# Later squares and norm per tile, more buffers for two transform steps, and weight casts spread out

### What does this kernel compute?

```python
z = rms_norm(h, norm_g) @ w_in
q, k, v, u, g = jnp.split(z, SPLITS, axis=-1)
...
a = window_attention(q, k, v, sink) @ w_attn_out
f = fourier_mix(u) @ w_fourier          # fft2 over the sequence and each group of 128 channels, real part
gates = jax.nn.sigmoid(g + b_gate)
merged = gates[..., :D_MODEL] * a + gates[..., D_MODEL:] * f
h = h + merged @ w_out
t = rms_norm(h, norm_g) @ w_up
h = h + jnp.square(jax.nn.relu(t)) @ w_down
```

### What was edited?

In each tile's turn ScalarE does the square sum of the tile two ahead after the copy of u, where it did it first; VectorE does the norm of the next tile after the sines and part of the transform's copies, where it did it first. FP[1] gets six buffers for its A step's input and four for its B step's, laid over the tiles' x buffers, so it waits for the last norm. Step C's output gets eight buffers for two. FP[0] loads its B input only when C's stores are done. The 16 casts of the up weights go from every third tile from 8 on to every fifth from 20 on. In the second block the load of Wout and the 16 casts of the down weights are issued three after each step of `first_mix`, where they were all issued ahead of it. A free slot follows each group of five B steps.

```diff
+    x_off = A.cur
...
-    souts = [A.alloc([128, 512], BF16) for _ in range(2)]
+    souts = [nc.alloc_sbuf_tensor_at("sout%d" % k, [128, 512], BF16, offset=F0.base + 1024 * k) for k in range(8)]
...
+    ucs_1 = [nc.alloc_sbuf_tensor_at("ux%d" % k, [128, 4, 512], BF16, offset=x_off + 4096 * k) for k in range(4)] + ucs
+    Yb_1 = Yb_p + [nc.alloc_sbuf_tensor_at("yx%d" % k, [128, KC_P, 512], BF16, offset=x_off + 8192 * k) for k in range(2)]
...
+            if s[0] == "B" and s[2] == 4:
+                slots_f.append(None)
...
-                    filled(e, H.key(H.last("A" if H is FS else "B")))
-                for j in range(2):
+                    e.wait_ge(S_xn.sem, S_xn.after(N - 1))
+                    filled(e, FP[0].key(FP[0].last("B")))
+                for j in range(len(F.ucs)):
                     load_u(F, j)
...
+                        if F is FP[0]:
+
+                            for d in range(8):
+                                stored(e, S_so, 19 - d)
-                        for q in range(2):
+                        for q in range(len(F.yb)):
                             load_y(F, q)
...
             for i in range(N + 2):
-                if i + 2 < N:
-                    statistics(i + 2)
                 if i < N:
                     half_transposed(i)
                 fourier(place.get((i, 0), []) + place.get((i, 1), []))
                 if 0 <= i - 1 < N:
                     copy_u(i - 1)
+
+                if i + 2 < N:
+                    statistics(i + 2)
                 fourier(place.get((i, 2), []))
...
             for i in range(N + 2):
-                if i + 1 < N:
-                    normalized(i + 1)
                 if i < N:
                     half_transposed(i)
                 fourier(place.get((i, 0), []))
...
-                fourier(place.get((i, 1), []) + place.get((i, 2), []))
+                fourier(place.get((i, 1), []))
+                if i + 1 < N:
+                    normalized(i + 1)
+                fourier(place.get((i, 2), []))
...
-                if 8 <= i < 56 and i % 3 == 2:
-                    cast_up((i - 8) // 3)
+                if 20 <= i < 100 and i % 5 == 0:
+                    cast_up((i - 20) // 5)
...
-                for kt in range(8):
-                    e.dma_start(out=Wout[:, kt, :], in_=w_out[kt * 128:(kt + 1) * 128, :]).then_inc(S_wout.sem, 16)
-                for k in range(16):
-                    e.dma_start(out=wdn_bf[k, :, :].rearrange("p (a b) -> p a b", b=1024),
-                                in_=w_dn[k, :, :].rearrange("p (a b) -> p a b", b=1024)).then_inc(S_wdn.sem, 16)
+                def load_late(k):
+                    if k < 8:
+                        e.dma_start(out=Wout[:, k, :], in_=w_out[k * 128:(k + 1) * 128, :]).then_inc(S_wout.sem, 16)
+                    elif k < 24:
+                        e.dma_start(out=wdn_bf[k - 8, :, :].rearrange("p (a b) -> p a b", b=1024),
+                                    in_=w_dn[k - 8, :, :].rearrange("p (a b) -> p a b", b=1024)).then_inc(S_wdn.sem, 16)
+
+
+                late = 0
                 for (what, j) in first_mix:
                     attention(0, what, j)
+                    for _ in range(3):
+                        load_late(late)
+                        late += 1
```

More of the change, by code:

```diff
@@ L317, in build_program @@
     S_uc, S_ya, S_ybs, S_ybp = slots("uc_in", 2), slots("ya_out", 3), slots("ybs_in", 2), slots("ybp_in", 2)
-    S_fo, S_so = slots("f_out", 2), slots("so_out", 2)
+    S_uc1, S_yb1 = slots("uc1_in", 6), slots("yb1_in", 4)
+    S_fo, S_so = slots("f_out", 2), slots("so_out", 8)
     S_xh, S_yo = slots("xh_in", 4), slots("y_out", 4)
@@ L379, in build_program, with __init__ @@
     class Fourier:
-        def __init__(self, tag, sq, na, nb, nbo, kc, fa, tb, yb, u_src, y_scr, c0, q0):
-            self.tag, self.sq, self.na, self.nb, self.nbo, self.fa, self.tb, self.yb = tag, sq, na, nb, nbo, fa, tb, yb
-            self.u_src, self.y_scr, self.c0, self.q0 = u_src, y_scr, c0, q0
+        def __init__(self, tag, sq, na, nb, nbo, kc, fa, tb, ucs, S_uc, c0, yb, S_yb, u_src, y_scr, y0):
+            self.tag, self.sq, self.na, self.nb, self.nbo, self.fa, self.tb = tag, sq, na, nb, nbo, fa, tb
+            self.ucs, self.S_uc, self.c0, self.yb, self.S_yb = ucs, S_uc, c0, yb, S_yb
+            self.u_src, self.y_scr, self.y0 = u_src, y_scr, y0
             self.ka = na // 2 + 1
@@ L403, in last @@
             return max(m for m, s in enumerate(self.steps) if s[0] == kind)
-    FS = Fourier("fs", 2, NA_S, NB_S, NBO_S, KC_S, fa_s, TB_s, Yb_s, u_s, y_s, 0, 0)
-    FP = [Fourier("fp%d" % s, s, NA_P, NB_P, NBO_P, KC_P, fa_p, TB_p, Yb_p, u_p[s], y_p[s],
-                  NB_S // 4 + s * (NB_P // 4), s * (1 - (2 - KA_P) // KC_P)) for s in range(2)]
+    FS = Fourier("fs", 2, NA_S, NB_S, NBO_S, KC_S, fa_s, TB_s, ucs, S_uc, 0, Yb_s, S_ybs, u_s, y_s, 0)
+    FP = [Fourier("fp0", 0, NA_P, NB_P, NBO_P, KC_P, fa_p, TB_p, ucs, S_uc, NB_S // 4, Yb_p, S_ybp, u_p[0], y_p[0],
+                  NB_S // 4),
+          Fourier("fp1", 1, NA_P, NB_P, NBO_P, KC_P, fa_p, TB_p, ucs_1, S_uc1, 0, Yb_1, S_yb1, u_p[1], y_p[1],
+                  NB_S // 4 + NB_P // 4)]
     order_f = [FS, FP[0], FP[1]]
@@ L450, in evacuate @@
         if kind == "A":
-            k = F.c0 + j // 4
+            k = F.y0 + j // 4
             if k >= 3:
@@ L474, in evacuate @@
             k = F.number[("C", j, g)] - F.number[("C", 0, 0)]
-            if k >= 2:
-                stored(e, S_so, k - 2)
+            if k >= 8:
+                stored(e, S_so, k - 8)
             rows = 128 if j < 4 else 4
-            dst, src = souts[k % 2][0:rows, :], b.tile[0:rows, :]
+            dst, src = souts[k % 8][0:rows, :], b.tile[0:rows, :]
         e.wait_ge(b.full, u + 1)
@@ L554, in fourier @@
                 if kind == "A":
-                    k = F.c0 + j // 4
+                    k, n_ = F.c0 + j // 4, len(F.ucs)
                     if j % 4 == 0:
-                        e.wait_ge(S_uc[k % 2].sem, S_uc[k % 2].after(k // 2))
-                    e.matmul(b.tile[0:2 * F.ka, :], lhsT=F.fa[0:F.na, 0:2 * F.ka], rhs=ucs[k % 2][0:F.na, j % 4, :],
+                        e.wait_ge(F.S_uc[k % n_].sem, F.S_uc[k % n_].after(k // n_))
+                    e.matmul(b.tile[0:2 * F.ka, :], lhsT=F.fa[0:F.na, 0:2 * F.ka], rhs=F.ucs[k % n_][0:F.na, j % 4, :],
                              start=True, stop=True).then_inc(b.full, 1)
@@ L563, in fourier @@
                         e.wait_ge(t_.sem, t_.after(0))
-                    k = F.q0 + j
+                    n_ = len(F.yb)
+                    yb, s_ = F.yb[j % n_], F.S_yb[j % n_]
                     if g == 0:
[L566 to L569, removed]
+                        e.wait_ge(s_.sem, s_.after(j // n_ if F.long else j // n_ * 2 + 1))
                     k0, n, rows = F.cuts[j], F.cuts[j + 1] - F.cuts[j], 128 if g < 4 else 4
@@ L577, in fourier @@
                             for ri in range(2):
-                                ins = e.matmul(out, lhsT=F.yb[k % 2][0:F.nb, 2 * i + ri, c0:c0 + rows],
+                                ins = e.matmul(out, lhsT=yb[0:F.nb, 2 * i + ri, c0:c0 + rows],
                                                rhs=F.tb[0:F.nb, k0 + i, ri, kind_, 0:h, :], start=(ri == 0), stop=(ri == 1))
                         else:
-                            ins = e.matmul(out, lhsT=F.yb[k % 2][0:2 * F.nb, i, c0:c0 + rows],
+                            ins = e.matmul(out, lhsT=yb[0:2 * F.nb, i, c0:c0 + rows],
                                            rhs=F.tb[0:2 * F.nb, k0 + i, kind_, 0:h, :], start=True, stop=True)
@@ L644, in load_u @@
             def load_u(F, j):
-                k = F.c0 + j
-                e.dma_start(out=ucs[k % 2][0:F.na, :, :].rearrange("p b c -> p (b c)"),
+                k, n_ = F.c0 + j, len(F.ucs)
+                e.dma_start(out=F.ucs[k % n_][0:F.na, :, :].rearrange("p b c -> p (b c)"),
                             in_=F.u_src.rearrange("(na nb) c -> na (nb c)", nb=F.nb)[:, j * 2048:(j + 1) * 2048]
-                            ).then_inc(S_uc[k % 2].sem, 16)
+                            ).then_inc(F.S_uc[k % n_].sem, 16)
             def load_y(F, j):
-                k, k0, n = F.q0 + j, F.cuts[j], F.cuts[j + 1] - F.cuts[j]
+                k0, n = F.cuts[j], F.cuts[j + 1] - F.cuts[j]
+                yb, s_ = F.yb[j % len(F.yb)], F.S_yb[j % len(F.yb)]
                 if F.long:
-                    e.dma_start(out=F.yb[k % 2][0:F.nb, 0:2 * n, :],
-                                in_=F.y_scr[2 * k0:2 * (k0 + n), :, :].rearrange("m b c -> b m c")
-                                ).then_inc(S_ybs[k % 2].sem, 16)
+                    e.dma_start(out=yb[0:F.nb, 0:2 * n, :], in_=F.y_scr[2 * k0:2 * (k0 + n), :, :].rearrange("m b c -> b m c")
+                                ).then_inc(s_.sem, 16)
                 else:
                     for ri in range(2):
```

(46 more changed lines are left out.)

### Where does the old version spend its time?

One profiled execution on the slowest core, in us unless ns is written; L12 is line 12 of the kernel. 1 busy time (PEld: TensorE's weight loads), 2 busy tenths in 40 slices (PEclk: granted clock), 3 DMA queues, 4 the chain that ended last, 5 costly groups with the idle time before them and its releaser, 6 DMA issues.

```text
span 3287.4 us, 49427 instructions; the slowest of 8 cores (3268.7 to 3287.4 us)
## 1 busy us (share of the span) xinstructions
PE 2779.6 (85%) x16357; PEld 1376.1 (42%) x16357; DVE 1357.4 (41%) x1906; ACT 1075.5 (33%) x2097; POOL 576.3 (18%) x665
## 2 busy tenths in 40 slices
PE   5866866756237999999999999999999999999998
PEld 4533444434103444444444444444444444444443
DVE  3654542324222525344352534445252434525242
ACT  3555542323222324232332413233241313324131
POOL 2531221223031212011111101111110111212000
PEclk9988877778558999999999999999999999999999
DMA  7799664365395342424344242433424243342413
GB/s 193 201 242 221 213 219 137 117 161 141 100 127 139 122 160 84 153 96 135 114 129 159 79 158 92 140 115 124 159 84 160 90 135 115 129 154 84 172 66 122
DMA packets 166594, 455.14 MB, mean 138 GB/s; under 512 B 34101, under 2 KB 60941, under 8 KB 165587
## 3 DMA queue, kind: packets, MB, share of 16 engines
q1 hardware_dynamic: 151423, 399.15, 37.3%
q0 software_dynamic: 14928, 52.84, 8.5%
HBM read 400.03 MB, written 96.72 MB: 151 GB/s over the span
## 4 chain that ended last, share of the span: by engine, by line
PE 66%; issue 2%; DVE 1%; another core or an unknown queue 1%; ACT 1%; POOL 1%; DMA 1%; DVEq 0%; POOLq 0%; SPq 0%; ACTq 0%
PE ps L1305 20%; PE ps L1291 18%; PE ps L1247 10%; PE ps L1272 5%; PE ps L1231 3%; PE ps L1261 3%; PE ps L1256 3%; PE ps L1204 2%; PE ps L1177 2%; DVE sb L1490 1%; PE ps L1197 1%; DMA sb<-V_scr 1%; PE ps L1213 0%; POOL mT L1587 0%
## 5 line engine op out<-in xcount | busy, mean ns | idle before, releaser
L1305 PE MATMUL ps<-sb,sb 128*128 128x512 bf16 x3072 | 666.9, 379 | 0.4
L1291 PE MATMUL ps<-sb,sb 128*128 128x512 bf16 x2688 | 618.4, 385 | 0.4 <-DMA sb<-wup_bf 0.4
L1305 PEld LDWEIGHTS ps<-sb,sb 128*128 128x128 bf16 x3072 | 299.7, 98 | 365.6 <-issue 5.9
L1291 PEld LDWEIGHTS ps<-sb,sb 128*128 128x128 bf16 x2688 | 264.6, 99 | 325.3 <-issue 21.3
L1497 DVE TENSOR_TENSOR sb<-ps,sb 128x512 f32<-128x512 f32 x192 | 132.6, 691 | 643.7 <-PE ps L1305 566.9
L1548 DVE TENSOR_TENSOR sb<-sb 128x512 bf16<-128x512 f32 x384 | 258.1, 700 | 283.0 <-ACT sb L1467 280.2
L1247 PE MATMUL ps<-sb,sb 128*128 128x512 bf16 x1536 | 349.5, 381 | 20.4 <-DMA sb<-xnT_scr 20.4
L1467 ACT ACTIVATE sb<-ps 128x512 f32<-128x512 f32 x384 | 225.5, 598 | 418.0 <-PE ps L1291 399.7
L1568 POOL TENSOR_TENSOR sb<-sb,sb 128x512 bf16<-128x512 bf16 x184 | 210.1, 1162 | 750.1 <-ACT sb L1417 750.1
L1587 POOL TENSOR_TENSOR mT<-sb,sb 128x512 bf16<-128x512 f32 x96 | 121.4, 1264 | 1141.1 <-DVE sb L1531 1141.1
L1531 DVE TENSOR_TENSOR sb<-ps,sb 128x512 f32<-128x512 f32 x192 | 131.7, 691 | 331.4 <-PE ps L1256 314.7
(11 more groups left out here) (115 smaller groups left out, 2750.6 us busy)
## 6 DMA issues: line engine op xcount, KB each, us to landing
sb<-wup_bf SPq DMA_DIRECT2D x192, 512.0 KB, 3.6
sb<-wdn_bf SPq DMA_DIRECT2D x192, 512.0 KB, 3.6
sb<-xsr SPq DMA_DIRECT2D x81, 512.0 KB, 7.6
sb<-xp SPq DMA_DIRECT2D x64, 512.0 KB, 6.7
yp<-sb SPq DMA_DIRECT2D x32, 512.0 KB, 2.7
xnT_scr<-sb SPq DMA_DIRECT2D x48, 256.0 KB, 7.0
sb<-xnT_scr SPq DMA_DIRECT2D x12, 1024.0 KB, 9.8
y_s<-sb SPq DMA_DIRECT2D x19, 440.0 KB
```

Of the source, the lines that this page charges most:

```text
L1291: ins = e.matmul(b.tile[:, :], lhsT=wups[j % 3][:, kt, (f % 2) * 128:(f % 2 + 1) * 128], rhs=xnT[st % 2][:, :, kt, :], start=(kt == 0), st ...
L1305: ins = e.matmul(b.tile[:, :], lhsT=actT[:, i * 4 + f, t * 128:(t + 1) * 128], rhs=wdns[j % 4][:, f, :], start=(i == 0 and f == 0), stop=( ...
```

### How fast was the old version?

| what | value |
|---|---|
| median of 3 runs | 3285.8 us (3284.1 to 3585.46) |
| profiled execution | 3288.96 us, span of the slowest core 3287.4 us |
| spans of the 8 cores | 3268.7 to 3287.4 us |
| TensorE matmuls busy | 2779.6 us, 85% of the span |
| VectorE / ScalarE / GpSimd busy | 1357.4 / 1075.5 / 576.3 us |
| DMA | 455.14 MB, mean 138 GB/s |
| chain that ended last | TensorE 66% of the span |

### Faster or slower?

New time over old: 0.9853, so faster.

The changed kernel takes 0.9853 of the time before (95% interval 0.9823 to 0.9883): 3238.7 us against 3287.0 us, a gain of 1.5%. In four of its six executions on record, the profiled one among them, the cores of one die ran at a lower granted clock, so the ratio takes the mean of the other two (3240.78 and 3236.63 us) against that of three such executions of the kernel before, and the trace is read on the undisturbed die, cores 4 to 7, of which core 4 is shown.

The account below looks back on a forecast made before the run. Transfers limit the tile stream and a long TensorE-bound part follows unchanged, so earlier savings should carry through. The terms 15 - 5 + 18 + 4 + 35 + 5 = 72 us give 3214 us, 8 times in 10 between 3165 and 3255 us.

Parts of the forecast that it names:

- Main cause: Second block's first attention: of 70 us of waits for V, xnT and fT, 45 us back, less 10 us for GpSimd.
- The failed step: First step of the tail's transform: six buffers instead of two bring a chunk from about 7.5 to 4 us, saving some 18 us.
- The tail's second step: Second step of the tail's transform: four buffers save some 4 us.
- The tiles: Stream of tiles, limited by transfers: fewer weight casts there and squares no longer ahead of the copies give back about 15 us.
- the casts' later cost: Up-weight casts moved later, where the DMA was said to have room: a charge of 5 us.
- Step C's buffers: Last step of the long transform: more room brings about 5 us.
- The way to the other side: Tiles: later squares and norm free x's buffers later; each of 99 tiles grows 0.8 us, kernel ends near 3295 us.

### Why was the prediction right, and where it was wrong?

The prediction was 3214 us, with 3165 to 3255 us as the range; the kernel took about 3239 us (3240.78 and 3236.63). The direction and the range held. The gain was 1.5% (interval 1.2 to 1.8%), which is within 2%: the prediction gave that a chance of 0.38, and 0.57 to a larger gain. It was about 48 us on the slowest core and 57 us in the mean of the cores, where 72 us were forecast.

**Main cause: the casts of the down weights, and the load of Wout with them, no longer stand in front of the second block's first loads. Right in mechanism, and near in size.** The forecast was that of 70 us of TensorE's waits for V, xnT (the rows for the gates) and fT (the transform's result) 45 us would come back, and that 10 us of GpSimd's time would be lost, 35 us net. With this part of the change alone the kernel took 0.9882 of the time before, and the stretch from the tail's end to the first product with Wao (attention's output weights) fell from 99.6 to 67.7 us, 32 us net; in the whole change it fell to 67.0 us. On core 4 these waits fell by 39 us, from 64.8 to 25.5 us, and what is left is the wait for V, whose load is issued some 17 us after the tail's last step in either kernel. The load of fT landed after 11.6 us instead of 80.2 us. GpSimd's share of the price was smaller than the 10 us feared: the first attention grew from 28.3 to 33.8 us. The Trainium skill, page DMA: Bandwidth & Descriptors, section Queues, rings and completion order, says that each DMA engine goes round the queues that have work for it, a packet at a time; the trace agrees in so far as the small loads did get through beside the casts, late, but no run here shows the turns themselves.

**The failed step: that six buffers would bring a chunk of the tail's transform to about 4 us and save some 18 us.** The tail is the transform of the second short sequence, which runs after the last tile; its first step multiplies u in six chunks, each loaded from DRAM. The prediction took the waits for these loads for a lack of buffers. With six buffers the first five chunks still came 6.8 us apart, and first to last went from 38.4 to 37.0 us: 1.4 us saved. The loads themselves were slow: while they were queued the DMA moved 51 GB/s at 12.8% of its 16 engines, the time of two, and at that rate a load of 344 KB takes 6.9 us. Cutting each load of 86 rows into 80 and 6, with nothing else changed, raised this to 194 GB/s at 72.2%, brought the stretch to 9.5 us and the kernel to 0.9721 of the time before. So the buffers waited for transfers that used few engines. The Trainium skill, on the page DMA: Bandwidth & Descriptors, section Why a DMA increments its semaphore by 16 and not by 1, states that a transfer uses the largest number of engines, up to 16, that divides the slowest dimension on both sides. By that rule 86 rows go over 2 engines and 80 over 16, and the share of 12.8% and the effect of the split agree with it. The evidence was in the trace before: the first two chunks, whose loads were issued together, were as far apart (830.93 and 837.71 us) as a load takes at that rate.

**The tail's second step: 4 us forecast, about 2 us measured.** From the sixth chunk to the end of the step it took 27.3 us and takes 25.2 us.

**The tiles: 15 us forecast, 14 us measured at tile 66, the last ahead of the transform's steps; the casts' later cost was forecast as 5 us, and 9 us were lost up to the long transform's last step, C.** The first number was right for a reason that was half wrong, and so in part by luck. The casts of the up weights alone, spread out, brought tile 66 22 us earlier, and the moved squares and norm alone 0.6 us: the casts made the gain, and the new order made none of it. With both, TensorE waits 52.2 us for the norm from 164 to 328 us, where it had waited 60.9 us for ScalarE's copy, and only 14 of the 22 us are left. At the end no gain of the up casts alone is to be seen, ratio 1.0007 (0.9985 to 1.0029). The forecast held that the DMA had room where the casts went; there TensorE's waits for the long transform's loads of u grew from 4.1 to 16.6 us (core 4), and where the rest went stays open.

**Step C's buffers: 5 us forecast, 12 us measured.** The step fell from 40.0 to 28.2 us, and the 25.8 us that VectorE and ScalarE had waited for its stores were gone. No row stood behind the forecast of this term, and the buffers were not run alone.

**The way to the other side did not come about.** Later squares and norm were to slow every tile by 0.8 us. Alone they left tile 66 where it was and made the kernel slightly faster, ratio 0.9959 (0.9942 to 0.9976). Beside the moved casts, though, tile 66 came 8 us later than with the casts alone, so a cost of the later norm there is not ruled out.

Along the changed kernel's trace, in the mean of the cores, the gain is 5 us up to step C, 12 us in it, none from there to the tail, 4 us in the tail, 33 us from the tail's end to the first product with Wao, and 4 us after that which no experiment explains; but for rounding that is the 57 us. Against the forecast of 72 us the tail's two steps fell short by 18 us, the tiles with the casts' later cost by 5 us and the second block's start by 2 us; step C gave 7 us more than forecast, and the last 4 us were not forecast at all. So the range held because the largest term did, and in part because these two made up for more than half of what the tail lacked.

### What carries over to other kernels?

Before adding buffers to a transfer that an engine waits for, look at the DMA's share and rate while several such transfers are queued: a low share with work queued, as the 12.8% here, is a sign that the shape of the transfer is the limit, and more buffers then wait in the same line. Changing the shape of one load shows which it is. Bulk casts that nobody needs soon are to be issued after the small loads that the next stage starts with, even on another queue. A gain in an early stage counts only at the mark where the next stage ends: of the 22 us that the moved up casts gave the tiles, 1 us was left at the end.

### What did the runs show of the hardware that was not expected?

Loads of 86 rows of 4 KB moved at about 51 GB/s, in the time of two of 16 DMA engines, with two of them queued or six; cut into 80 and 6 rows, six such loads moved at 194 GB/s and held TensorE up only ahead of the first. While such narrow loads were queued, SyncE needed 22 us to issue six of them, and 8 us for the twelve parts after the cut. A load of 512 KB issued by SyncE took 80.2 us to land while 24 loads and casts issued by GpSimd were under way, and 11.6 us when they came a few at a time.
